# Gate projections of a head pair as 2x2 block products with seven multiplications

## The edit

Each gate's projection (2048 x 256 weights, 288 tokens) is split into 2x2 blocks: rows of weights in halves, columns in halves of 128, tokens in halves of 144. Seven products of 8 matmuls over 144 tokens stand in place of two tiles of 16 matmuls over 288. GpSimd forms four weight sums per gate in the ring slot (128x1024 elements each), VectorE forms the token sums once ahead of the stage. Per gate ScalarE copies three products out of PSUM, and VectorE combines the other four, with five operations; one tanh then covers both tiles. Filler is dealt out in half products (four matmuls over 144 tokens) and quarters of a branch tile (two matmuls over 288); none stands behind the pair's last product. The projections of the branches keep their form. GpSimd's loads for the next pair and its stores stand between the weight sums.

```diff
+        def factors(r, tokens):
+            b11, b12, b21, b22 = quarters(r % RING)
+            lo, hi = tokens[:, 0:8, :], tokens[:, 8:16, :]
+            return ((b11, lo[:, :, LO]), (b22, FS4), (b21, hi[:, :, LO]), (b12, lo[:, :, HI]), (b22, FS1), (b11, FS2), (b21, hi[:, :, HI]))
...
-        UNITS = ((0, "gb", 0), (1, "pb", 0), (0, "gb", 1), (1, "pb", 1), (2, "gm", 0), (1, "pm", 0),
-                 (2, "gm", 1), (1, "pm", 1), (3, "ga", 0), (3, "ga", 1))
+        PARTS = (("gb", 7), ("pb", 2), ("gm", 7), ("pm", 2), ("ga", 7))
...
+            def weight_sums(n, r):
+                b11, b12, b21, b22 = quarters(r % RING)
+                pool.wait_ge(*slot_full(r))
+                nc.gpsimd.tensor_tensor(b12, b22, b12, ALU.subtract).then_inc(s("st_pool"), 1)
+                pool.drain()
+                pool.wait_ge(s("st_mm"), 7 * n + 1)
+                nc.gpsimd.tensor_tensor(b11, b12, b11, ALU.add).then_inc(s("st_pool"), 1)
+                pool.drain()
+                pool.wait_ge(s("st_mm"), 7 * n + 2)
+                nc.gpsimd.tensor_tensor(b22, b22, b11, ALU.subtract).then_inc(s("st_pool"), 1)
+                pool.wait_ge(s("st_mm"), 7 * n + 3)
+                nc.gpsimd.tensor_tensor(b21, b11, b21, ALU.subtract).then_inc(s("st_pool"), 1)
...
+                def gate_half(part, x, h):
+                    n, r = 3 * j + GATE[part], R_PAIR + 4 * j + (0 if part == "gb" else GATE[part] + 1)
+                    if h == 0:
+                        gate_waits(part, x, n, r)
+                    w, tokens = factors(r, uT)[x]
+                    for c in range(4 * h, 4 * h + 4):
+                        ins = mm(merge_bank(j, part, x)[:, 0:HT], w[:, c, :], tokens[:, c, :], start=c == 0 and x < 6, stop=c == 7,
+                                 skip_group_check=x == 6)
...
+                def gate_waits(part, x, n, r):
...
+                    elif x == 2:
+                        pe.wait_ge(s("st_act"), 3 * n + 1)
+                    elif x == 3:
+                        pe.wait_ge(s("st_act"), 3 * n + 2)
+                        pe.wait_ge(s("st_pool"), 4 * n + 1)
+                    elif x == 4:
+                        pe.wait_ge(s("st_dve"), 4 * n + 1)
+                        pe.wait_ge(s("st_pool"), 4 * n + 3)
...
-                merge_mms(5)
+                merge_mms(10)
                 pe.wait_ge(s("rw_hat"), j + 1)
...
-                merge_mms(2)
+                merge_mms(3)
                 pe.wait_ge(s("rw_T"), j + 1)
...
+                    if r < NR - 1:
+                        merge_mms(2 if r else 1)
                 ins.then_inc(s("rw_y"), 1)
-                merge_mms(1)
+                merge_mms(2)
                 pe.wait_ge(s("rw_fin"), j + 1)
                 mm(bank[2][:, 0:T], blk, yy, start=True, stop=True).then_inc(s("rw_mean"), 1)
-                merge_mms(1)
+                merge_mms(len(todo))
                 pe.wait_ge(s("rw_dev"), j + 1)
                 mm(bank[3][:, 0:T], blk, t1, start=True, stop=True)
                 mm(bank[4][:, 0:T], blk, kk, start=True, stop=True).then_inc(s("rw_var"), 1)
-                merge_mms(len(todo))
...
                 A(gg, bank[5][:, 0:T], ACT.Copy).then_inc(s("rw_lact"), 1)
+                product_out("gb", 0)
+                product_out("gb", 1)
                 act.wait_ge(s("rw_cum"), j + 1)
...
+            def sixth_out(n, b, left, right, scale):
+                r2 = right.rearrange("p (a t) -> p a t", a=2)
+                dve.wait_ge(s("st_mm"), 7 * n + 6)
+                V.scalar_tensor_tensor(left[:, HI], b[:, 0:HT], scale, left[:, HI], ALU.mult, ALU.add).then_inc(s("st_dve"), 1)
+                dr()
+                V.tensor_tensor(r2, r2, twice(left[:, HI]), ALU.add)
...
                 V.tensor_tensor(t1, kk, lw[:, 1, 0:T], ALU.mult)
                 dr()
+                gate_out("gb", 2)
                 dve.wait_ge(s("rw_exp"), j + 1)
...
                 dve.wait_ge(s("rw_y"), j + 1)
                 V.tensor_copy(yy, bank[5][:, 0:T])
                 dr()
                 dve.sem_inc(s("rw_fin"), 1)
-                dve.wait_ge(s("so_free"), primed(j))
+                gate_out("ga", 5)
+                if j:
+                    dve.wait_ge(s("out_wkv"), 32 * j)
                 turn(SOb, SF)
```

More of the change, by code:

```diff
@@ L422, in finished, with merge_bank, gate_tiles @@
             return [u for u, k in quarters if k == 3]
-        UNITS = ((0, "gb", 0), (1, "pb", 0), (0, "gb", 1), (1, "pb", 1), (2, "gm", 0), (1, "pm", 0),
-                 (2, "gm", 1), (1, "pm", 1), (3, "ga", 0), (3, "ga", 1))
-        MG_LAST = (3, 8, 7, 10)
-        GATES = [sum(k[0] == "g" for _, k, _ in UNITS[:u + 1]) for u in range(10)]
-        PRODS = [u + 1 - g for u, g in enumerate(GATES)]
+        PARTS = (("gb", 7), ("pb", 2), ("gm", 7), ("pm", 2), ("ga", 7))
+        FIRST = {"gb": 0, "pb": 7, "gm": 9, "pm": 16, "ga": 18}
+        PER_PAIR = 25
+        GATE = {"gb": 0, "gm": 1, "ga": 2}
+        ST_WO = 3 * PAIRS
+        def merge_bank(j, part, x):
+            return bank[(PER_PAIR * j + FIRST[part] + x) % 2][:, 0:T]
+        def gate_tiles(j, part):
+            if part == "ga":
+                return Z[:, Z_K + j, :], Z[:, Z_V + j, :]
+            return mgs[:, 0, :], mgs[:, 1, :]
         w_in = a["w_in"][0]
@@ L694, in pair_in, with state_in @@
                 pool.dma_start(lst[0:32, 2, :], a["rwkv_w_g"][0][128:160, cs]).then_inc(s("rw_stage"), 16)
+            def state_in(j):
+                cs = bass.ds(j * P, P)
                 if j:
@@ L710, in _ @@
             pool.dma_start(dram_g, vec["grow"][0:2 * KC, :]).then_inc(s("g_out"), 16)
-            for j in range(PAIRS - 1):
-                pair_in(j + 1)
+            for j in range(PAIRS):
+                weight_sums(3 * j, R_PAIR + 4 * j)
+                if j + 1 < PAIRS:
+                    pair_in(j + 1)
+                weight_sums(3 * j + 1, R_PAIR + 4 * j + 2)
+                if j + 1 < PAIRS:
+                    state_in(j + 1)
+                weight_sums(3 * j + 2, R_PAIR + 4 * j + 3)
                 pair_out(j)
-            pair_out(PAIRS - 1)
             pool.wait_ge(s("oa_done"), PAIRS)
@@ L1000, in _ @@
             for j in range(PAIRS):
-                todo = [(u, k) for u, (_, kind, _) in enumerate(UNITS) for k in range(4 if kind[0] == "g" else 2)]
+                todo = [(part, x, h) for part, count in PARTS for x in range(count) for h in range(2 if count == 7 else 4)]
                 def merge_mms(n):
                     for _ in range(n):
[L1008 to L1021, removed]
-                        else:
-                            ins = mm(b[:, 0:T], wv[:, k0 + c, P * t:P * t + P], Z[:, z0 + c, :], start=c == 0, stop=c == last - 1)
-                    if 4 * k + 4 == last:
-                        ins.then_inc(s("mg_mm"), 1)
@@ L1027, in unit_waits @@
[L1027 to L1035, removed]
+                        part, x, h = todo.pop(0)
+                        if part[0] == "g":
+                            gate_half(part, x, h)
+                        else:
+                            plain_quarter(part, x, h)
@@ new lines, in gate_half @@
+                def gate_half(part, x, h):
[6 more added lines that the diff above has]
+                                 skip_group_check=x == 6)
+                    if h == 1:
+                        ins.then_inc(s("st_mm"), 1)
@@ new lines, in gate_waits @@
+                def gate_waits(part, x, n, r):
+                    if x == 0:
+                        pe.wait_ge(*slot_full(r))
+                    if x < 2:
+                        if part == "gb" and j:
+                            pe.wait_ge(s("st_dve"), 4 * n - 1 + x)
+                        elif part == "gb" and x:
+                            pe.wait_ge(s("u_forms"), 1)
+                        elif part != "gb":
+                            pe.wait_ge(s("mg_prod"), primed(4 * j + (1 if part == "gm" else 3) + x))
+                    elif x == 2:
[6 more added lines that the diff above has]
+                        pe.wait_ge(s("st_pool"), 4 * n + 3)
+                    elif x == 5:
+                        pe.wait_ge(s("st_act"), 3 * n + 3)
+                    else:
+                        pe.wait_ge(s("st_dve"), 4 * n + 2)
+                        pe.wait_ge(s("st_pool"), 4 * n + 4)
@@ new lines, in plain_quarter @@
+                def plain_quarter(part, x, h):
+                    k0, z0, g = (0, Z_Q, 0) if part == "pb" else (8, Z_MQ, 1)
+                    if h == 0:
+                        pe.wait_ge(*slot_full(R_PAIR + 4 * j + 1))
+                        pe.wait_ge(s("st_dve"), 4 * (3 * j + g) + 3 + x)
+                    wv = rslot[(R_PAIR + 4 * j + 1) % RING]
+                    for c in range(2 * h, 2 * h + 2):
+                        ins = mm(merge_bank(j, part, x), wv[:, k0 + c, P * x:P * x + P], Z[:, z0 + c, :], start=c == 0, stop=c == 7)
+                    if h == 3:
```

(165 more changed lines are left out.)

56 lines of the change are left out of this document (12 added, 44 removed).

## The program it belongs to

```python
u = _rmsnorm(x, lw['g_attn'])
zA, zq, zk, zv, ziq, zik, ziw, zmq, zg = _split(u @ lw['w_in'], IN_SIZES)
o_a, new_shift, new_wkv = _rwkv7_time_mix(zA, shift0, wkv0, lw)      # 16 heads x 64, a recurrence over tokens
...
gates = jax.nn.sigmoid(zg).reshape(B, T, N_BRANCH, D_MODEL)
mixed = (gates[:, :, 0] * (o_a @ lw['p_a']) + gates[:, :, 1] * (o_b @ lw['p_b'])
         + gates[:, :, 2] * (o_m @ lw['p_m']))
h = x + mixed @ lw['w_o']
```

## Baseline

| | |
|---|---|
| time, median of 3 runs | 2072.32 us (2071.98 to 2072.88) |
| profiled execution, its own time | 2073.1 us |
| span of the trace | 2071.3 us |
| TensorE busy | 1999.1 us, 97% of the span |
| VectorE, ScalarE, GpSimd busy | 631.2, 262.4, 138.7 us |
| chain that ended last | TensorE 88%, DMA 8% |
| pair stage (668 to 1354 us of the span), TensorE busy | 685.45 of 686.00 us |
| pair stage, VectorE busy | 299.58 us |

### Profiler output for the unedited kernel

One profiled execution on the slowest core, in us unless ns is written; L12 is line 12 of the kernel. 1 busy time (PEld: TensorE's weight loads), 2 busy tenths in 40 slices (PEclk: granted clock), 3 DMA queues, 4 the chain that ended last, 5 costly groups with the idle time before them and its releaser, 6 DMA issues.

```text
span 2071.3 us, 27544 instructions
## 1 busy us (share of the span) xinstructions
PE 1999.1 (97%) x11565; PEld 1362.7 (66%) x11565; DVE 631.2 (30%) x1689; ACT 262.4 (13%) x643; POOL 138.7 (7%) x151
## 2 busy tenths in 40 slices
PE   8999999999999999999999999999995999899997
PEld 6767888777777777777777777778883333333332
DVE  3063222212222443534435345333113222121212
ACT  2221111122111010110101101000111000000002
POOL 0010000000000000000000000013550000000000
PEclk9999999999999999999999999999997999999999
DMA  9563433443235142341433413376435999999997
GB/s 303 106 185 122 135 122 122 162 134 111 85 123 158 50 127 90 120 126 43 127 101 110 127 43 124 117 248 215 144 136 205 429 427 426 428 428 426 429 422 277
DMA packets 196703, 404.51 MB, mean 195 GB/s; under 512 B 11648, under 2 KB 166112, under 8 KB 181472
## 3 DMA queue, kind: packets, MB, share of 16 engines
q1 hardware_dynamic: 187616, 379.50, 50.3%
q0 software_dynamic: 6304, 19.14, 3.4%
q10 hardware_dynamic: 2656, 4.06, 0.6%
HBM read 392.01 MB, written 10.67 MB: 194 GB/s over the span
## 4 chain that ended last, share of the span: by engine, by line
PE 88%; DMA 8%; DVE 1%; issue 1%; SPq 1%; DVEq 0%; another core or an unknown queue 0%; ACT 0%; ACTq 0%
PE bank L815 20%; PE bank L1021 19%; PE bank L1023 7%; PE bank L1172 6%; PE bank L1281 6%; PE bank L812 5%; PE bank L1314 3%; DMA Z<-in_w 3%; PE bank L1131 3%; DMA SC<-in_w 3%; PE bank L1331 2%; DMA ring<-in_w 2%; PE bank L1264 2%; PE bank L1072 1%; PE bank L1066 1%; PE bank L779 1%
## 5 line engine op out<-in xcount | busy, mean ns | idle before, releaser
L815 PE MATMUL bank<-uT,ring 128*128 128x288 f32 x1696 | 428.1, 408 | 0.5 <-DVE uT L1770 0.5
L1021 PE MATMUL bank<-uT,ring 128*128 128x288 f32 x1536 | 406.4, 414 | 0.0
L815 PEld LDWEIGHTS bank<-uT,ring 128*128 128x128 f32 x1696 | 317.1, 190 | 88.7 <-issue 6.2
L1021 PEld LDWEIGHTS bank<-uT,ring 128*128 128x128 f32 x1536 | 282.6, 190 | 79.0 <-issue 3.1
L1023 PE MATMUL bank<-Z,ring 128*128 128x288 f32 x512 | 140.5, 417 | 0.0
L812 PE MATMUL bank<-ring,Z 128*128 128x256 f32 x512 | 117.4, 382 | 0.0
L1023 PEld LDWEIGHTS bank<-Z,ring 128*128 128x128 f32 x512 | 92.6, 189 | 25.6 <-issue 1.4
L812 PEld LDWEIGHTS bank<-ring,Z 128*128 128x128 f32 x512 | 95.4, 190 | 16.1 <-issue 2.3
L1281 PE MATMUL bank<-ring,Z 128*64 128x512 f32 x256 | 91.4, 623 | 8.3 <-issue 8.3
L1281 PE MATMUL bank<-Z 128*64 128x512 f32 x256 | 90.2, 618 | 4.4 <-issue 4.4
L1606 ACT ACTIVATE Z<-bank 128x288 f32<-128x288 f32 x48 | 19.7, 411 | 584.0 <-PE bank L1021 584.0
(11 more groups left out here) (437 smaller groups left out, 2187.9 us busy)
## 6 DMA issues: line engine op xcount, KB each, us to landing
ring<-in_w_in SPq DMA_DIRECT2D x102, 1024.0 KB, 7.8
Z<-in_w SPq DMA_DIRECT2D x31, 2048.0 KB, 30.2
ring<-in_w SPq DMA_DIRECT2D x30, 2048.0 KB, 30.6
SC<-in_w SPq DMA_DIRECT2D x21, 2048.0 KB, 29.1
FORM<-in_w SPq DMA_DIRECT2D x10, 2048.0 KB, 34.1
ring<-in_w_mem_kv SPq DMA_DIRECT2D x16, 1024.0 KB, 6.6
ring<-in_w_o SPq DMA_DIRECT2D x16, 1024.0 KB, 6.7
ring<-in_p_b SPq DMA_DIRECT2D x8, 1024.0 KB, 10.5
```

What stands on the lines that cost most here:

```text
L815: ins = mm(b[:, 0:T], wv[:, c, P * t:P * t + P], uT[:, c, :], start=c == 0, stop=c == KC - 1)
L1021: ins = mm(b[:, 0:T], wv[:, c, P * t:P * t + P], uT[:, c, :], start=c == 0, stop=c == last - 1)
```

## A guess before measuring

The prediction took TensorE to bound the pair stage: 2072 - 40 (matmuls removed) + 22 (stalls) + 6.5 (bare tail and token sums) = about 2060 us, between 2038 and 2081, with a 0.65 chance of faster.

## Measured

The changed kernel took 2177.52 us (median of 4 runs, 2173.49 to 2178.88) against 2072.6 us for the kernel before on the same chip: a ratio of 1.05, 95% interval 1.0482 to 1.0518. It is 104.9 us slower, where 12 us of gain were forecast.

What follows compares the result with a forecast made beforehand.

Steps and rivals of the forecast that it cites:

- GpSimd's sums I expect to keep up.: Pair stage: GpSimd's weight sums were expected to be ready in time; no cost was put on them in the sum.
- TensorE is the bound, so matmul time taken out is worth its full length, as long as no new wait opens.: Pair stage: TensorE has no idle time at full clock, so removed matmul time counts fully unless new waits open.
- That gains about 5 us a pair.: TensorE's gate matmuls: 47.0 us a pair replaced by 21 products taking 42 us; 40 us gained in all.
- 2.7 us of stall a pair: New TensorE waits: 1 us at a pair's start, 1.5 us ahead of the variance, plus small waits; 22 us in all.
- "about 5 us" behind the last pair: After the eighth pair, VectorE's tail is no longer hidden by filler: about 5 us added.
- The rival that the prediction named: Waits between products cost 5.5 us a pair, giving about 2082 us; no own chance, slower overall had 0.20.

## Looking back

### Why the prediction was wrong

**The main cause.** GpSimd's weight sums, single operations of 128x1024 elements that read two operands in SBUF, hold most of VectorE's operations that work within SBUF (tensor-tensor, scalar-tensor-tensor, tensor-scalar, copy and scan, but not transposes or reciprocals) until the sum ends. Twelve sums of 2.35 us a pair lengthened VectorE's chain between the recurrence's steps, and TensorE, which had been busy without a gap, waited for it and then ran for a while at half its clock. With the sums cut to an eighth of their elements the kernel took 2068.75 us in place of 2177.52; with sums in short pieces that took about as long (2.08 us each, most of the elements left out) it took 2072.61; and with twelve full sums a pair, whose results nothing reads, added to the kernel before, it took 2161.5 us in place of 2072.4.

**"GpSimd's sums I expect to keep up."** This is the step that failed. The forecast asked only whether a sum would be ready when TensorE wanted it, and there it was right: in the changed kernel no wait of TensorE ended on GpSimd. What the sums do to VectorE was no term of the sum at all. The trace of the kernel before held one sign of it. In its output projection, where such sums already ran, VectorE's combinations beside a sum read PSUM, and took 0.31 us as without one; but ahead of them one token sum, which takes 0.31 us elsewhere, met a weight sum, took 2.30 us and ended 0.16 us behind it:

```profile
1393.38 2.62 POOL L735 TENSOR_TENSOR ring<-ring 128x1024 f32<-128x1024 f32 x1 [37.34 <-DMA ring<-in_w_o]
...
1393.86 2.30 DVE L2132 TENSOR_TENSOR FORM<-SC 128x144 f32<-128x144 f32 x1
```

In the pair stage most of VectorE's chain works within SBUF: a subtraction of 0.49 us took 2.44, a copy of 0.33 us 2.32, another subtraction of 0.48 us 2.63, a scaling of 0.43 us 4.14, in a row in the pair looked at. Operations with an operand in PSUM stayed at 0.49 us, and transposes were not held either (0.20 us each in the middle of a sum).

The Trainium skill, "SBUF — State Buffer", section "Who interferes with whom", says that a VectorE instruction with two SBUF inputs contends with a GpSimd instruction that reads SBUF, that copies and tensor-scalar operations can contend too, and that whoever issues first has the shared pair of ports for its whole instruction. The trace agrees on which operations were held: the mean of the squares (two inputs in SBUF) rose from 0.46 to 2.71 us, of a copy from 0.33 to 2.31 and of a scaling from 0.43 to 2.52. It agrees that GpSimd can be the one that stands, 2.57 us behind a row of four of VectorE's operations where the sums were added to the old products. It does not show that the first to start is the one that goes on: in seven pairs the squares' record starts 0.35 to 0.37 us ahead of the sum's and still ends 0.33 us behind it. GpSimd's recorded spans are rough, so the order stays open.

**"TensorE is the bound, so matmul time taken out is worth its full length, as long as no new wait opens."** The condition decided. Per pair, TensorE's work fell by 3.4 us: with short sums the pairs are 84.6 us apart and hold 17.8 / 8 = 2.2 us of waits, against 85.8 us and none before. In the changed kernel the waits are (42.6 + 29.3 + 9.1 + 0.6) / 8 = 10.2 us a pair, and the pairs are 98.2 us apart, so 98.2 - 85.8 + 3.4 - 10.2 = 5.6 us a pair are left. That remainder is the clock: behind the waits the granted clock was 0.52 of full for 9.70 us and 0.74 for 6.00 us, which is 9.63 x 0.48 + 5.97 x 0.26 = 6.2 us of lost work in the pair looked at. Over the whole stage TensorE was busy for 89 us in stretches at 1.2 GHz, and half of that is again 5.6 us a pair. The forecast had no term for it. With short sums, whose waits were at most 1.9 us, the clock stayed at 1.00 in the pair looked at. Eight pairs at 12.4 us and the 5.0 us behind the last one make 104 of the 104.9 us.

**"That gains about 5 us a pair."** The measured gain in TensorE's work is 3.4 us. The pace was taken from uninterrupted products (2.0 us); dealt out in halves between the recurrence's steps a product took 2.16 us, which is 21 x 0.16 = 3.4 us a pair more. The old pieces of four matmuls had such joints too (2.04 us from start to start against 1.96 at the uninterrupted pace, 24 x 0.08 = 1.9 us a pair), which gives part of it back: 5 - 3.4 + 1.9 = 3.5. Both are estimates that give every product and every piece such a joint.

**"2.7 us of stall a pair", "about 5 us" behind the last pair.** These prices, for the waits that the new order of products and filler opens, held once the sums were short: 1.5 us ahead of the variance, 0.7 us for the ScalarE copy and the third product's combination, and 5.0 us of bare tail. So moving the filler from behind a pair's last product was no main cause: with the sums short it stayed moved, and the kernel took 2068.75 us, 0.15% less than before (with most of the sums' elements left out).

**The rival that the prediction named, that product, copy, combination and weight sum follow each other with too little filler between (about 2082 us),** was not what happened with sums of this length. It is real at another: with sums in so many short pieces that they took 4.0 us on average and over 5 us at a pair's start, and hardly held VectorE, TensorE waited 39.3 us for GpSimd and the kernel took 2122.66 us.

### What to carry to other kernels

Before work moves to an idle engine, look at what the operations of its neighbour read during that time, not only whether the engine has time: here GpSimd was nearly idle (3.76 us of an 86 us pair), and 28 us of sums a pair made the kernel 105 us slower through VectorE. Such a hold does not show as waiting: the held instructions appear as busy and simply take longer, so compare the mean time of the same instruction before and after, and see whether its end falls behind the other engine's end. And a bound engine that starts to wait loses more than the wait, since its clock may fall: of the new cost here (10.2 us of waits and 5.6 us of clock a pair) over a third came from there.

### What the runs showed of the hardware that was not expected

- A 128x1024 weight sum on GpSimd (2.35 us) held VectorE's tensor-tensor, copy, tensor-scalar, scalar-tensor-tensor and scan operations within SBUF; a scan of 0.82 us took 3.69 us. Operations with a PSUM operand and transposes ran at their usual 0.49 and 0.20 us beside it, and so did a reciprocal within SBUF (1.95 us, beside the sums that were added to the old products).
- Cut into operations of 128x2 elements (one every 0.15 us where VectorE stood still, one every 0.23 us beside its operations), about the same engine time left VectorE almost undisturbed: the squares took 0.47 us against 2.71 us under full sums. Whether the full sums, cut in such pieces, would leave it as free is open: these runs left most of their elements out.
- One scaling took 4.14 us, longer than a single sum: it began at 1072.89, behind one sum and while GpSimd issued DMAs, and ended with the next sum at 77.03. What held it before that sum began at 1074.50 the trace does not show. The squares (0.35 us ahead of their sum) and the scan of 3.69 us (0.64 us ahead) also began while GpSimd issued DMAs and were held; but a scaling that began amid the same issues as the scan took its usual 0.46 us, so the issues as the cause stay open.
